# The fifth adaLN weight group, moved from the routing gap into the first mixer

## What was changed

Group 4 becomes pieces 20 to 23, the values' weights (the fifth input piece, `WIN0[4]`) piece 24, the output projection's 25 and 26; the experts start at 27 as before. The load of group 4 is issued ahead of piece 24, its matmuls stand ahead of the value jobs, and its row is stored before attention, which now waits for four stores where it waited for three.

```diff
-WIN0 = [4, 5, 10, 15, 20]
-WOUT0 = [21, 22]
+WIN0 = [4, 5, 10, 15, 24]
+WOUT0 = [25, 26]
-ADA = [0, 6, 11, 16, 23, WIN1 - 4]
+ADA = [0, 6, 11, 16, 20, WIN1 - 4]
@@ sync: loads
             for c in range(2, 5):
                 load_ada(c - 1)
+                if c == 4:
+                    load_ada(4)
                 load_in0(c)
             for c in range(2):
                 load(WOUT0[c], wout0_v[:, :, c * NC:(c + 1) * NC])
-            load_ada(4)
             stream_experts(0, MOE0)
@@ gpsimd
             adaln_out(3)
             load_mod(2)
             qk_scale(7)
+            adaln_out(4)
 ...
             pool.wait_ge(sc_mm, HEADS * TT)
-            adaln_bias(4)
 ...
             store_xn(0)
-            adaln_sum(4)
@@ ORDER0, for TensorE and ScalarE
-                  + [("ada", 3)]
+                  + [("ada", 3), ("ada", 4)]
                   + [("job", 17), ("sn", 7)] + [("job", n) for n in (18, 19, 20)])
@@ scalar, in moe
-                if layer == 0:
-                    adaln_move(4)
@@ vector, ahead of attention
-            dve.wait_ge(ada_st, 16 * 3)
+            dve.wait_ge(ada_st, 16 * 4)
@@ tensor, ahead of attention
-            pe.wait_ge(ada_row, 4 - 1)
+            pe.wait_ge(ada_row, 4)
@@ tensor, in moe
-                if layer == 0:
-                    adaln(4)
 ...
-                if layer == 0:
-                    pe.wait_ge(ada_row, 4)
```

## What the kernel has to compute

```python
for layer in range(DEPTH):
    mod = (jax.nn.silu(c) @ ada_w[layer] + ada_b[layer])[:, None, :]
    sh_m, sc_m, g_m, sh_f, sc_f, g_f = jnp.split(mod, 6, axis=-1)
    h = rms_norm(x, norm_mix[layer]) * (1.0 + sc_m) + sh_m
    y = even_mixer(h, ...) if layer % 2 == 0 else odd_mixer(h, ...)
    x = (x + g_m * y).astype(x.dtype)
    h = rms_norm(x, norm_ffn[layer]) * (1.0 + sc_f) + sh_f
    x = (x + g_f * moe_ffn(h, router_w, router_b, ...)).astype(x.dtype)
```

## Where the time went without the edit

| | us |
|---|---|
| median of 3 runs | 1971.16 |
| lowest to highest | 1968.91 to 1976.89 |
| span of the profiled execution (its own time isn't listed apart from the three runs) | 1968.0 |
| TensorE busy in it | 1588.1 (81%) |
| VectorE busy | 454.2 (23%) |
| value projections, four jobs | 222.9 to 251.5 |
| group 4's matmuls, in the routing | 387.0 to 394.1 |
| first expert's first product | starts 420.6 |

### Its profile

The page is one execution under the profiler, slowest core; times in us unless marked ns, Lnnn a source line. Parts: engine busy times, 40 slices in busy tenths (PEclk is TensorE's granted clock), DMA queues, the critical chain, the costliest instruction groups (busy, mean ns, idle before and its releaser), DMA issues.

```text
span 1968.0 us, 20134 instructions
## 1 busy us (share of the span) xinstructions
PE 1588.1 (81%) x6385; PEld 681.6 (35%) x6386; DVE 454.2 (23%) x1142; ACT 358.3 (18%) x713; POOL 249.7 (13%) x403
## 2 busy tenths in 40 slices
PE   5998978858887888888559998795787888887782
PEld 2433434323333333333223444442333333333330
DVE  1154062431111111111140411315111111111113
ACT  2237451300000000000133611202000000100001
POOL 3002230211111011111200000000111120111111
PEclk8999999879999999999869999896899999999986
DMA  8736810369999979899385212012599996999983
GB/s 252 277 137 224 301 44 28 119 267 410 401 412 378 375 271 404 325 415 423 151 320 192 86 54 86 0 43 97 228 405 385 354 394 259 379 412 414 405 371 133
DMA packets 98438, 522.98 MB, mean 266 GB/s; under 512 B 17404, under 2 KB 17568, under 8 KB 64592
## 3 DMA queue, kind: packets, MB, share of 16 engines
q1 hardware_dynamic: 81296, 487.05, 63.4%
q0 software_dynamic: 16368, 33.13, 4.9%
q10 hardware_dynamic: 720, 2.10, 0.3%
HBM read 519.56 MB, written 24.69 MB: 277 GB/s over the span
## 4 chain that ended last, share of the span: by engine, by line
PE 50%; issue 24%; DVE 9%; DMA 7%; ACT 4%; POOLq 2%; POOL 1%; DVEq 1%; PEldq 1%; SPq 1%; PEld 1%; ACTq 0%
PE PS L1613 47%; DMA ring<-in_moe_w 5%; DMA ring<-in_ada_w 1%; PEldq L1617 1%; PE PS L1807 1%; DVE cols L1275 1%; POOLq L630 1%; ACT S L973 1%; PE PS L1789 1%; PE PS L1662 1%; PEld PS L1613 1%; DVE S L1298 1%; DMA S<-xn_d,S 1%; POOL y_d L575 1%; DVE S L1451 1%
## 5 line engine op out<-in xcount | busy, mean ns | idle before, releaser
L1613 PE MATMUL PS<-ring,S 128*64 128x512 f32 (+1 forms) x3136 | 759.6, 626 | 137.5 <-issue 64.0
L1613 PEld LDWEIGHTS PS<-ring,S 128*64 128x64 f32 (+1 forms) x3136 | 258.2, 144 | 591.0 <-issue 548.2
L1613 PE MATMUL PS<-ring,hT 128*128 128x512 f32 (+1 forms) x800 | 300.3, 626 | 15.6 <-DVE hT L1444 9.3
L1449 DVE TENSOR_TENSOR S<-S,PS 128x256 f32<-128x256 f32 x64 | 26.9, 420 | 693.3 <-ACT S L969 693.3
L1613 PEld LDWEIGHTS PS<-ring,hT 128*128 128x128 f32 (+1 forms) x800 | 119.5, 178 | 184.5 <-issue 168.6
L1613 PE MATMUL PS<-hT,ring 128*128 128x512 f32 x384 | 171.0, 602 | 2.7 <-issue 2.7
L969 ACT ACTIVATE S<-PS 128x256 f32<-128x256 f32 x64 | 24.5, 383 | 586.5 <-PE PS L1613 586.5
L568 POOL TENSOR_TENSOR cols<-cols 128x1 f32<-128x1 f32 x72 | 13.7, 190 | 891.1 <-ACT S L978 724.0
L1613 PEld LDWEIGHTS PS<-hT,ring 128*128 128x128 f32 x384 | 73.4, 193 | 99.7 <-issue 98.9
L978 ACT ACTIVATE S<-PS 128x512 f32<-128x512 f32 x64 | 38.2, 597 | 274.7 <-PE PS L1613 274.7
L571 POOL DMA_INDIRECT S<-xn_d,S x78 | 75.1, 963 | 73.3 <-DVE S L1435 49.9
(11 more groups left out here) (292 smaller groups left out, 1064.2 us busy)
## 6 DMA issues: line engine op xcount, KB each, us to landing
ring<-in_moe_w SPq DMA_DIRECT2D x192, 2048.0 KB, 15.7
ring<-in_ada_w SPq DMA_DIRECT2D x24, 2048.0 KB, 17.3
ring<-in_od_w_in SPq DMA_DIRECT2D x6, 2048.0 KB, 19.3
ring<-in_ev_w_in SPq DMA_DIRECT2D x5, 2048.0 KB, 13.7
S<-y_d POOLq DMA_DIRECT2D x8, 1024.0 KB, 8.0
ring<-in_ev_w_out SPq DMA_DIRECT2D x2, 2048.0 KB, 8.5
xn_d<-S POOLq DMA_DIRECT2D x8, 512.0 KB, 6.0
ring<-in_od_w_out SPq DMA_DIRECT2D x2, 2048.0 KB, 8.3
```

The lines of the kernel that those rows point to most:

```text
L1449: vec.tensor_tensor(hx_[:, 256:512], hx_[:, 0:256], h1, ALU.mult)
L1613: return ten.matmul(out, lhsT, rhs, start=first, stop=last)
```

## Timing with the edit

The kernel now needs 1.2% more time.

| | before | after |
|---|---|---|
| median, us | 1972.1 (4 runs, 1968.91 to 1976.89) | 1993.36 (4 runs, 1990.01 to 1997.67) |
| ratio to before | | 1.0115, 95% interval 1.008 to 1.0151 |
| span of the profiled execution | 1968.0 | 1992.1 (its own time 1993.83) |

The change makes the kernel 1.15% slower, 21.3 us of the medians. (The kernel before has a fourth run here, so its median is 1972.1 in place of 1971.16 us.)

The account below looks back on a forecast made before the run. TensorE was taken to bound the first mixer, VectorE the routing gap. Weight wait (about 13), matmuls (7.1) and clock (2.6) sum to 22.7 us; with 0.5 for the store and 1.5 given back, net +21.7: 1993 us, range 1983 to 2001.

Parts of the forecast that it names:

- TensorE sets the pace in the first mixer: First mixer, about 183 to 251.5 us: TensorE's matmuls follow each other, value projections starting 0.74 us after group 3.
- A wait for pieces 22 and 23, about 13 us: First mixer, behind group 3: TensorE waits for two 2 MB loads, 10.8 us of transfer, about 13 with issue and landing.
- The matmuls, 7.1 us: First mixer: group 4's matmuls, moved there, add 7.1 us to the path.
- The clock, 2.6 us: First mixer, after the wait: 2.6 us more, as the first expert's product took 9.73 us after idle time, the next 7.09.
- The fourth store, 0.5 us allowed: Before attention: GpSimd's add and store of group 4 should end just as the values do; 0.5 us allowed.
- Nothing back for the matmuls in the routing gap: Routing gap, where group 4 leaves: VectorE sets the pace, so removing 7.08 us of TensorE matmuls gives nothing back.
- 1.5 us back from a freer gather: First token gather, waited for 6.64 us: with expert weights loaded during attention it shares the queues with nothing; perhaps 1.5 us back.

## Review

### Why the prediction was right, and where a step of it was not

The forecast was 1993 us (1983 to 2001), slower by over 0.5% with a chance of 0.88; measured were 1993.36 us, 1.0115 times the time before (1.008 to 1.0151).

**The main cause.** Group 4's 8 MB now stand ahead of the values' weights in the six-slot ring. Before, the values' weights were issued at 188.2 us, 35 us ahead of their use. Now group 4's last two pieces (22 and 23) and the values' piece are issued together, at 220.8 to 222.1 us, when group 3 has freed its slots, and TensorE has nothing to do until they land. In the changed kernel it waits 15.90 us for pieces 22 and 23 and then multiplies group 4 in 9.79 us, together the 25.69 us that were added; the values' piece lands during these matmuls. With only the loads moved and every operation left where it was, TensorE waited 20.45 us for the values' weights, attention's first scores came 21.98 of these 25.69 us later, and the kernel took 1.0102 times as long (1.0073 to 1.0131), nearly the whole loss. With the order in the ring turned round (the values' weights first, group 4 multiplied behind the third value projection), the wait was gone, the scores came 7.69 us later than before, and the kernel took 1.0013 times as long (0.9988 to 1.0037).

**TensorE sets the pace in the first mixer.** Right: from group 3 to attention's first scores 25.69 us were added, and the scores still waited 0.69 us for the last values' eviction, as before.

**A wait for pieces 22 and 23, about 13 us.** The mechanism was right, the size too small: 15.90 us. The prediction took 10.8 us for the 4.19 MB of the two pieces at 388 GB/s and some 2 for issue and landing. From the issue of piece 22 (220.8 us) to the landing of piece 23 (236.5 us) the load queue moved 5.17 MB: 0.98 MB of later pieces went in beside them, an estimated 2.5 us at 388 GB/s, which the prediction had left out. The remaining 2.4 us, by the same estimate, are the start: in the first 1.2 us the queue moved 0.01 MB. With 2 MB fewer in these two pieces the wait was 8.86 us. The Trainium skill (DMA: Bandwidth & Descriptors, "Queues, rings and completion order") says that each DMA engine consumes descriptors in ring order, while completion as such isn't first in, first out; here the three loads landed in their order, 9.5, 15.1 and 19.9 us after their issues.

**The matmuls, 7.1 us, as a term beside the wait.** They take 7.07 us at full clock, also when moved alone (7.88 us later at the scores, with the hand-over). But the terms don't stand side by side: the values' own piece is still on its way when group 4's lands. With 28 of the 32 matmuls left out the scores came only 2.7 us earlier, since a new wait of 3.62 us for that piece and the low clock took the rest. The loads alone cost 21.98, the matmuls alone 7.88, both together 25.69 us, not 29.9. The prediction left this third piece out. Beyond the 2.5 us above it did no harm to the sum, as the matmuls were there to cover it.

**The clock, 2.6 us.** Right: after 15.9 us without work the granted clock was 0.50 (1.2 GHz) and group 4 took 9.79 in place of 7.07 us, 2.72 more. With the wait filled by matmuls whose result nobody reads it stayed at 1.00 (2.4 GHz) and the group took 7.07. This agrees with the Trainium skill (TensorE: Matmul & The Clock Gate, "Part 1: The HAM clock gate"), that an idle TensorE is throttled to 1.2 GHz and that activity releases it.

**The fourth store, 0.5 us allowed.** None was seen: the store was ready at 273.5 us, the values at 275.7. With group 4 multiplied behind the third value projection it cost 0.48 us.

**Nothing back for the matmuls in the routing gap.** Right for TensorE's 7.08 us: where they stood, it now waits 8.83 us for VectorE in place of 2.67. But 0.84 us did come back, for a reason that the prediction hadn't: in the kernel before, a step of VectorE's took 1.13 us beside GpSimd's bias add for group 4, and 0.29 us once that add had left the gap. With only the loads moved, where the add stays in the gap, the step took 1.12 us.

**1.5 us back from a freer gather.** Too much: its wait went from 6.64 to 6.35 us, though the loads beside it went from 411 GB/s (410 to 415 us before) to none (434 to 439 us after). All that lies between attention's first scores and the first expert became 0.65 us shorter.

So the total agrees better than its terms: 23.2 us foreseen ahead of attention (with the 0.5 for the store) against 25.69 in the trace, 1.5 given back against 0.65. That 1993 and 1993.36 lie so close is in part luck. The two traces differ by 24.1 us and the medians by 21.3, and the interval of the ratio spans about 16 to 30 us, so the medians can't judge the terms. From the first expert on, the two executions differ by 3.0 us less and 3.6 us more; the first lies in the first expert's matmuls (8.41 and 3.65 us against 9.73 and 5.34), and neither is explained.

### What to carry to other kernels

In a ring that loads in a fixed order, moving one group forward delays everything behind it: ask first which piece now comes later than its use, and when its slot is freed, not only when the moved group's own weights land. Here the loss went away by order, in the ring and on TensorE together: the pieces needed next go first, and the moved group follows under them. That gained nothing over the kernel before either (1.0013, 0.9988 to 1.0037). A wait and work placed behind it overlap with the next load in the queue, so such terms must not be added before one has looked at what the queue holds third. And an experiment that alters data which a later router reads changes the later work: judge it in the trace up to that point, or leave the data alone.

### What the runs showed of the hardware

- The low clock cost about the same after 8.86 us without matmuls (the group took 9.91 us) as after 15.90 us (9.79 us), and the first value projection paid a similar price after 20.45 us (9.36 in place of 7.11 us).
- The 8 KB store of an adaLN row was waited for 5.33 us in the kernel before, beside weight loads at 400 GB/s; in the changed kernel group 4's, issued at 271.59 us when the ring's loads had ended (7 GB/s from 270 to 275 us), was over by 273.48 us, 1.3 us after its issue had ended.
- While GpSimd added a row of 128x512 (1.26 us), a VectorE step on 128x128 that otherwise takes 0.29 us took 1.13 us in the kernel before and 1.12 us in the one with only the loads moved.
- Three 2 MB loads issued within 1.3 us landed in their order, but not one by one: when the second had landed, 0.98 MB of later ones had been moved too.
- The clock differs between executions where the stage itself was not changed: attention's stretch ran at 0.97 in the changed kernel and at 0.89 in the one with the wait filled, and took 5.4 us more up to the router's first product. The Trainium skill (TensorE: Matmul & The Clock Gate, "Part 1: The HAM clock gate") says that how many matmuls run slow differs from run to run of one kernel with the phase of the clock's monitor; these two executions agree with that, but don't show its cause.
